# Router stage in a new order, the common expert branch last in the program, head loops two ahead

**Profile.** One profiled execution on the slowest core, in us unless ns is written; L12 is line 12 of the kernel. 1 busy time (PEld: TensorE's weight loads), 2 busy tenths in 40 slices (PEclk: granted clock), 3 DMA queues, 4 the chain that ended last, 5 costly groups with the idle time before them and its releaser, 6 DMA issues. The chain is left out here.

```text
span 2160.2 us, 26271 instructions
## 1 busy us (share of the span) xinstructions
PE 2077.1 (96%) x9730; PEld 1310.0 (61%) x9731; DVE 569.1 (26%) x1247; ACT 398.1 (18%) x769; POOL 6.1 (0%) x23
## 2 busy tenths in 40 slices
PE   8999999999999999999999899999999999999999
PEld 7678333333343343333333677878888886888888
DVE  4633111111111111111111366221000794220001
ACT  3431121211212111222111122220000222210000
POOL 0000000000000000000000000000000000000000
PEclk9998899999999999999999899999999999999999
DMA  8254799999989988999999733524444433324420
GB/s 319 80 189 169 291 422 422 421 422 422 406 343 412 422 368 347 422 422 422 422 422 422 284 112 115 195 79 155 147 148 154 169 123 117 117 99 155 156 78 20
DMA packets 78301, 562.24 MB, mean 260 GB/s; under 512 B 8832, under 2 KB 9216, under 8 KB 10144
## 3 DMA queue, kind: packets, MB, share of 16 engines
q1 hardware_dynamic: 77328, 554.94, 64.7%
q0 software_dynamic: 912, 6.42, 0.7%
HBM read 557.14 MB, written 4.19 MB: 260 GB/s over the span
## 5 line engine op out<-in xcount | busy, mean ns | idle before, releaser
L424 PE MATMUL bank<-xn,ring 128*128 128x256 f32 x2144 | 469.5, 380 | 5.6 <-DVE xn L1614 5.0
L771 PE MATMUL bank<-ring,B 128*64 128x512 f32 x1920 | 431.9, 599 | 22.4 <-DMA ring<-in_stream 20.3
L424 PEld LDWEIGHTS bank<-xn,ring 128*128 128x128 f32 x2144 | 407.4, 190 | 64.8 <-issue 9.7
L1163 ACT ACTIVATE B<-bank 128x512 f32<-128x512 f32 (+3 forms) x294 | 152.7, 530 | 1211.9 <-PE bank L424 424.2
L771 PEld LDWEIGHTS bank<-ring,B 128*64 128x64 f32 x1920 | 131.1, 137 | 301.1 <-issue 229.9
L790 PE MATMUL bank<-ring,B 128*64 128x512 f32 x960 | 212.6, 596 | 0.0
L1080 PE MATMUL bank<-B,ring 128*128 128x256 f32 x704 | 155.2, 379 | 0.0
L1080 PEld LDWEIGHTS bank<-B,ring 128*128 128x128 f32 x704 | 134.1, 190 | 17.9
L790 PEld LDWEIGHTS bank<-ring,B 128*64 128x64 f32 x960 | 66.3, 137 | 124.9 <-issue 124.9
L1897 DVE TENSOR_TENSOR B<-bank,mbias 128x512 f32<-128x512 f32 x34 | 23.5, 691 | 406.2 <-PE bank L756 406.2
L424 PE MATMUL bank<-xg,ring 128*128 128x256 f32 x416 | 99.1, 394 | 9.7 <-DMA ring<-in_stream 9.7
(11 more groups left out here) (309 smaller groups left out, 1488.8 us busy)
## 6 DMA issues: line engine op xcount, KB each, us to landing
ring<-in_stream SPq DMA_DIRECT2D x524, 1024.0 KB, 15.8
mem_kv<-ring POOLq DMA_DIRECT2D x2, 1024.0 KB, 7.1
B<-mem_kv POOLq DMA_DIRECT2D x2, 1024.0 KB, 6.4
xT<-in_x SPq DMA_DIRECT2D x1, 1024.0 KB, 5.0
ring<-in_mem SPq DMA_DIRECT2D x1, 1024.0 KB, 17.9
mem_kv<-xg POOLq DMA_DIRECT2D x1, 1024.0 KB, 4.2
xg<-mem_kv POOLq DMA_DIRECT2D x1, 1024.0 KB, 5.1
out_y<-xT SPq DMA_DIRECT2D x4, 256.0 KB, 2.3
```

The costliest lines, as they stand in the source:

```text
L424: mm = pe.matmul(dst[:, m, :], tile(u, m * C + k), rhs[:, k, :], start=(k == 0), stop=(k == C - 1))
L771: mm = pe.matmul(PS[4 + kind][NARROW * h:NARROW * (h + 1), :], xs[:, k % 4, NARROW * (k // 4):NARROW * (k // 4 + 1)], ring[:, expert_slot( ...
L1163: return act.activation(out_, in_, fn, **kw)
```

**Old kernel.**

| | before |
|---|---|
| median of 3 runs | 2160.8 us |
| profiled execution | 2162.02 us, span 2160.2 us |
| TensorE matmul busy | 2077.1 us (96%) |
| VectorE busy | 569.1 us (26%) |
| ScalarE busy | 398.1 us (18%) |
| read from HBM | 557.14 MB, mean 260 GB/s |
| granted clock, mean | 0.991 |

**Task.**

```python
def moe_ffn(xn, w_router, b_router, ...):
    logits = xf @ w_router + b_router
    top_v, top_i = lax.top_k(logits, TOP_K)
    gates = softmax(top_v)
    ...                     # each expert e on the tokens that chose it:
    ((u + 1.0) * glu) @ w_down[e] + b_down[e]

def cross_attn(hn, memn, wq, wk, wv, q_gain, k_gain, wo):
    q = rmsnorm((hn @ wq).reshape(bsz, t_len, C_HEADS, C_HEAD_DIM), q_gain)
    ...
    p = softmax(q @ k * C_HEAD_DIM ** -0.5)
    return (p @ v) @ wo

for l in range(2):
    h = h + mixer(rmsnorm(h))
    h = h + cross_attn(rmsnorm(h), rmsnorm(mem), ...)
    h = h + swiglu(rmsnorm(h), ...)
```

**Patch.** Four things are changed. In the router stage the statistic is put inside the second half of the router's products, the counting products come ahead of half of the transposes, ScalarE's exponentials come ahead of its copies of the tokens, and VectorE computes the gates after the flag. The two branches of the expert stage change places under the opposite condition, and the first gather of tokens goes into each branch, with preloading products between its steps. The spread of a norm's scale stands behind product 13 of the unit's 16, where it stood behind product 15. In the head loops ScalarE and VectorE work two heads ahead, and in cross attention the scores of the first two heads stand ahead of the last query unit.

```diff
-                stationary(u, dst, xg, gained(n), {(0, 7): lambda: stat(n), (1, 6): lambda: spread(n)})
+                stationary(u, dst, xg, gained(n), {(0, 7): lambda: stat(n), (1, 4): lambda: spread(n)})
...
+                    elif k == 3:
+                        stat(1)
                     mm = pe.matmul(PS[5][:, tk * E:(tk + 1) * E], xg[:, k, tk * P:(tk + 1) * P], wr[:, k, :],
                                    start=(k == 0), stop=(k == C - 1))
             mm.then_inc(S["rout_mm"], 1)
-            stat(1)
-            for g in range(4):
+
+            def tokens_major(g):
...
+            tokens_major(0)
+            tokens_major(1)
             pe.wait_ge(S["mask_ready"], 1)
...
+            tokens_major(2)
+            tokens_major(3)
+            preload((0, 1, 2, 3))
...
+            def first_tokens():
+
+                pe.wait_ge(S["tok_ready"], 4)
+                pick_tokens(0, 0)
+                gates_major()
+                preload((4, 5))
+                turn_tokens(0, 0)
+                preload((6, 7))
+                pe.wait_ge(S["gt_ready"], 1)
...
-            pick_tokens(0, 0)
-            turn_tokens(0, 0)
-            with pe.If(most < WIDE + 1):
+            with pe.If(most > WIDE):
+                first_tokens()
+                with pe.Fori(0, E) as e:
+                    for b in range(BLOCKS):
+                        pe.wait_ge(M["xs_ready"], nth(e * BLOCKS + b, 0))
+                        wide_pass(e * BLOCKS + b, e, b == BLOCKS - 1)
...
+            with pe.Else():
+                first_tokens()
                 with pe.Fori(0, E) as e:
                     pe.wait_ge(M["xs_ready"], nth(e, 0))
...
-            with pe.Else():
-                with pe.Fori(0, E) as e:
-                    for b in range(BLOCKS):
...
+                first = 12 + 4 * l
+                for j in range(3):
+                    query(j)
+                    if j:
+                        head_sum(4 * l + j - 1, PS[5])
...
+                score(first, two(2)).then_inc(S["score_mm"], 1)
+                head_sum(4 * l + 2, PS[5])
+                score(first + 1, two(3)).then_inc(S["score_mm"], 1)
+                query(3)
...
+                heads(first, 4, score, output, begun=True, turned=last_sum)
+                output_linear(c_o, co[l], (S["o_ready"], first, 2))
...
                 exps(first)
+                exps(first + 1)
                 for a in range(first, first + count):
-                    if a + 1 < first + count:
-                        exps(a + 1)
                     if fill:
                         fill(a)
...
                     f(pT[:, a % 2, :, :], two(6 + a % 2), ACT.Copy).then_inc(S["pT_ready"], 1)
+                    if copied:
+                        copied(a)
+                    if a + 2 < first + count:
+                        exps(a + 2)
                     act.wait_ge(S["o_mm"], a + 1)
...
+            f(small[:, 24:25], V("eps6"), ACT.Exp)
+            act.wait_ge(S["lg_ready"], 2)
+            for tk in range(2):
+                last = f(exr[:, tk, :], lg[:, tk, 0:E], ACT.Exp, bias=gs[:, tk:tk + 1])
+            last.then_inc(S["gex_ready"], 1)
             act.wait_ge(S["std_ready"], DEVS[1] + 2)
             for g in range(4):
                 act.wait_ge(S["tok_mm"], g + 1)
...
+                def last_deviation(a):
+                    if a == first:
+                        act.wait_ge(S["cqstat_mm"], 4 * l + 4)
+                        f(rq[:, 6:8], PS[0][:, T + 6:T + 8], ACT.Sqrt, scale=1.0 / T, bias=V("eps6"))\
+                            .then_inc(S["cqstd_ready"], 1)
...
                 maxima(first)
+                maxima(first + 1)
+                divide(first)
                 for a in range(first, first + count):
-                    if a + 1 < first + count:
-                        maxima(a + 1)
-                    divide(a)
                     if between:
                         between(a)
+                    if a + 1 < first + count:
+                        divide(a + 1)
+                    if a + 2 < first + count:
+                        maxima(a + 2)
...
             dve.tensor_copy(flag[:, :], cnt[:, 0:1]).then_inc(S["flag_ready"], 1)
+            link(dve.tensor_reduce(gs[:, 2:4], exr[:, :, :], AX, ALU.add))
+            link(dve.reciprocal(gs[:, 2:4], gs[:, 2:4]))
+            tt(G[:, :, 0:E], exr[:, :, :], along(gs[:, 2:4], E), ALU.mult).then_inc(S["lg_ready"], 1)
```

More of the change, by code:

```diff
@@ L481, in part_linear, with heads @@
                     mm.then_inc(S["units_done"], 1)
-            def heads(first, count, score, output, fill=None, fill_sum=None):
+            def heads(first, count, score, output, fill=None, fill_sum=None, begun=False, turned=None):
                 def scores(a):
@@ L500, in outputs @@
                     mm.then_inc(S["pT_mm"], 1)
+                    if turned:
+                        turned(a)
                     if a + 2 < first + count:
@@ L508, in outputs @@
                     output(a, two(4 + a % 2)).then_inc(S["o_mm"], 1)
-                scores(first)
-                scores(first + 1)
+                if not begun:
+                    scores(first)
+                    scores(first + 1)
                 for a in range(first, first + count):
@@ L675, in _ @@
                 for k in range(C):
-                    pe.wait_ge(S["xg_ready"], C + k + 1)
-                    if tk == 0 and k == 0:
-                        pe.wait_ge(S["router_loaded"], 48)
+                    if tk == 0:
+                        pe.wait_ge(S["xg_ready"], C + k + 1)
+                        if k == 0:
+                            pe.wait_ge(S["router_loaded"], 48)
+                    elif k == 3:
+                        stat(1)
                     mm = pe.matmul(PS[5][:, tk * E:(tk + 1) * E], xg[:, k, tk * P:(tk + 1) * P], wr[:, k, :],
@@ L690, in _, with preload @@
                 mm.then_inc(S["tok_mm"], 1)
-            for c in range(C):
-                mm = pe.matmul(PS[c // 2][:, (c % 2) * T:(c % 2 + 1) * T], tb("ident"), xT[:, c, :],
-                               start=(c % 2 == 0), stop=False, skip_group_check=True)
+            def preload(chunks):
+                for c in chunks:
+                    pe.matmul(PS[c // 2][:, (c % 2) * T:(c % 2 + 1) * T], tb("ident"), xT[:, c, :],
+                              start=(c % 2 == 0), stop=False, skip_group_check=True)
+            tokens_major(0)
+            tokens_major(1)
             pe.wait_ge(S["mask_ready"], 1)
@@ L701, in _, with gates_major @@
             mm.then_inc(S["cnt_mm"], 1)
[L702 to L705, removed]
+            tokens_major(2)
+            tokens_major(3)
+            preload((0, 1, 2, 3))
+            def gates_major():
+                pe.wait_ge(S["lg_ready"], 3)
+                for tk in range(2):
+                    mm = pe.transpose(PS[7][0:E, tk * P:(tk + 1) * P], G[:, tk, 0:E], tb("ident"))
+                mm.then_inc(S["gt_mm"], 1)
+            def first_tokens():
[6 more added lines that the diff above has]
+                pe.wait_ge(S["gt_ready"], 1)
             def select_T(n, frees):
@@ L858, in _ @@
             pe.wait_ge(S["flag_ready"], 1)
-            pe.wait_ge(S["tok_ready"], 4)
-            pe.wait_ge(S["gt_ready"], 1)
             most = pe.value_load(flag[0:1, 0:1], min_val=0, max_val=T)
-            pick_tokens(0, 0)
-            turn_tokens(0, 0)
-            with pe.If(most < WIDE + 1):
+            with pe.If(most > WIDE):
[4 more added lines that the diff above has]
+                        wide_pass(e * BLOCKS + b, e, b == BLOCKS - 1)
+                pe.wait_ge(M["y_ready"], E * BLOCKS + 1)
+                pe.wait_ge(M["selT_ready"], E * BLOCKS + 1)
+                scatter_halves(E * BLOCKS, 0)
+                scatter_halves(E * BLOCKS, 1)
+            with pe.Else():
+                first_tokens()
                 with pe.Fori(0, E) as e:
@@ L1007, in cross, with query @@
                 cq, c_o = AT[f"cq{l}"], AT[f"co{l}"]
-                for j in range(4):
+                def query(j):
                     if j >= 2:
@@ L1014, in cross @@
                         stationary(cq + j, two(j % 2), xn, normed(cross_norm(l)) if j == 1 else None)
[L1015 to L1022, removed]
                 def score(a, bank):
                     h = (a - 12) % 4
-                    pe.wait_ge(S["cq_raw"], 4 * l + 4)
+                    pe.wait_ge(S["cq_raw"], 4 * l + h + 1)
                     for b in range(2):
@@ L1040, in output, with last_sum, head_sum @@
                     return mm
[L1042 to L1046, removed]
+                first = 12 + 4 * l
[3 more added lines that the diff above has]
+                        head_sum(4 * l + j - 1, PS[5])
+                if l == 0:
+                    pe.wait_ge(S["kv_back"], 32)
+                else:
+                    pe.wait_ge(S["kn_ready"], 4)
+                    pe.wait_ge(S["cv_ready"], 8)
```

(72 more changed lines are left out.)

**Estimate beforehand.** TensorE, busy 2077.1 of 2160.2 us, was taken to bound the kernel, leaving only idle gaps to win. The sum 2160.8 - 9 - 1.5 + 1 - 5.5 - 2 - 1 = 2142.8 us gave 2143 us, range 2133 to 2154.

**After the run.** Run time went down by 0.89%.

The changed kernel takes 2141.32 us (median of 4 runs, 2140.47 to 2142.28) against 2161.06 us before; the ratio is 0.9911, 95% interval 0.9896 to 0.9926, so it is 19.7 us faster. The predicted time, 2143 us, was 1.7 us off, in good part by luck: the traces show that it came out so for partly other reasons.

A forecast was written before the change was run, and what follows sets the result against it.

The forecast's parts named there:

- TensorE bounds the kernel; only its idle gaps can be won back: Whole kernel: TensorE is busy 2077.1 of 2160.2 us, so the change can only win back its idle gaps.
- The flag comes about 6 us earlier: Ahead of the expert loop: exponentials off the chain, earlier statistic and gates behind the flag bring the flag about 6 us sooner.
- Jump at the head: the first loop product about 1 us later: Loop entry: the moved jump eats 4 to 9 us; first loop product 1 us later, within 4 us either way.
- The loop itself only shifts: Expert loop: it only shifts in time; no gain or loss was counted inside it.
- At the exit 9 us go, and 1 to 2 us more: Behind the expert loop: with no jump left, 9 us of issue waits go, perhaps 1 to 2 us more from long-running products.
- 5.5 us in the cross attentions, 1 us in the other head loops: Attention: waits for probabilities covered, for transposed ones partly, about 1.5 us per stage left; 5.5 us won, other head loops 1 us.
- 0.4 us on each of five waits for xn, 2 us: Norms: the spread two products earlier gives about 0.4 us on each of TensorE's five waits for xn, 2 us.
- -9.5 us for branches and router stage: Router stage and branches: -9 and -1.5 us at the loop's exit, +1 us for the later first loop product.
- -7.5 us for cross attention and spread: Cross attentions and norms: -5.5 us from covered waits for probabilities, -2 us from the earlier spread.
- -1 us for the other head loops: Head loops outside the cross attentions: 1 us won.

**Why the prediction was right, and which of its steps failed.**

The time was right because errors of opposite sign cancelled, which is luck. The kernel became 19.7 us faster for this main reason: the new router stage (13.2 us, by putting it back while the common branch stands first) and the cross attentions with the earlier spread (12.0 us from the sparse attention to the end in the two traces; 6.4 and 1.9 us when the head loops and the spread were put back one at a time) outweigh the exchange of the branches, which as built costs 9.9 us: with the branches alone put back the kernel took 2131.5 us instead of 2141.3 us. Some 4 us more, ahead of the router stage, could not be put down to any edit.

- **"TensorE bounds the kernel; only its idle gaps can be won back"**: held. Its matmul busy time changed by 4 us, the span by 21 us.
- **"The flag comes about 6 us earlier"**: held in direction; it came 4.9 us earlier, counted from the first router product.
- **"Jump at the head: the first loop product about 1 us later"**: in absolute time it came 4.1 us earlier, because the stretch ahead of the router stage was 4.8 us shorter; counted from the first router product it came 0.7 us later, which is near the size given. With the branches alone put back it comes 7.5 us earlier than that. The jump stalls TensorE for 4.07 us ahead of the first gather, and its granted clock averages 0.70 there instead of 1.00, so that the gather takes 3.68 instead of 1.94 us.
- **"The loop itself only shifts"**: this step failed. The second pass begins with a new stall of 5.40 us, and its first 64 products then take 16.76 us, where the same pass takes 13.95 us with the old order. So the loop became 2.4 us longer, although its start is faster than before (granted clock 1.00 from 226 to 242 us, 0.87 before). The stall needs the jump across the uncommon branch with the gather behind it: it goes when that branch is left out (2129.4 us), when the old order is put back (2131.5 us), or when the gather stands ahead of the branch (2134.3 us). That it is a fetch of code is argued: a packet of the instruction queue runs within it, but with the old order one also runs where the second pass starts without a stall.
- **"At the exit 9 us go, and 1 to 2 us more"**: the exit is 8.9 us shorter, so the two stalls were read well, but they were counted as a gain of the exchange. The jump there costs only 2.1 us once the router stage is in its new order (2131.5 us with that jump, 2129.4 us without the uncommon branch): one stall of 4.14 us is left, and without it TensorE waits 2.1 us for VectorE and runs at a lower clock somewhat later (1.7 us). The 1 to 2 us more did not come: these 1.7 us took their place.
- **What turned the sign**: in the kernel before, with the gather ahead of the jump, the exchange alone wins 8.6 us (2153.2 against 2161.8 us), some 4 us of it ahead of the edit. Two things differ in the changed kernel. The gather was moved from ahead of the branch into it: with the gather put ahead of the branch and the branches left exchanged, the time falls from 2141.3 to 2134.3 us, 7.0 of the 9.9 us. And the exchange has less to win at the exit, where the old order now stalls once (4.14 us) and not twice (4.26 and 4.66 us): even with the gather ahead it wins nothing (2134.3 us, with runs from 2131.6 to 2138.7 us) against the 2131.5 us of the old order.
- **"5.5 us in the cross attentions, 1 us in the other head loops"**: with all head loops put back the kernel took 2147.8 us, so together they are worth 6.4 us, as predicted. By the trace it is 7.2 us and 0.9 us, less 1.7 us behind the loop. The mechanism held in part: TensorE's waits for probabilities, 3.6 us in the two cross attentions, are gone, and those for transposed ones fell from 4.7 to 3.5 us; the table loads rose from 58 to 62, two per stage as foreseen.
- **"0.4 us on each of five waits for xn, 2 us"**: undersized by the trace. The waits went from 5.0 us to none, and with the spread put back they returned with 4.6 us. The median itself became only 1.9 us longer, so the size stays open between the two.
- **Not foreseen**: some 4 us of the 4.8 us ahead of the router stage. The kernel before with its branches alone exchanged, whose code is the same up to there, also reached the router stage at 194.7 us instead of 198.8 us, with the granted clock at 1.00 from 163 to 172 us where the profile of before has 0.68.

The prediction's -9.5 us for branches and router stage became -4.1 us in the traces (from the first router product to the first scores of the sparse attention); its -7.5 us for cross attention and spread became -12.0 us; its -1 us for the other head loops stands against -4.8 us ahead of the router stage.

The Trainium skill, page "Runtime: NRT & Kernel Launch", section "Instruction fetch mechanics", says that a taken branch whose target lies outside the pages that the engine holds "forces a DMA fetch of the target page before execution can continue". The trace agrees: stalls of 4 to 5 us (4.07 us at the head in the changed kernel, 4.26 us at the exit in the kernel before) stand where the program jumps across the uncommon branch, and packets of the instruction queue run there. The second stall behind the loop, 4.66 us in the kernel before, stands three products behind the jump, in code without one. The same section of the Trainium skill says that code is refilled in blocks of 16 KiB; 0.77 MB in 47 packets agrees.

Open stays why the loop stalls at its second pass when the gather is inside the branch, and why one of the two stalls behind the loop goes with the new router stage. A shift of the code by 128 instructions left the stall of the second pass in place (2141.1 us against 2141.3 us); other shifts were not tried. Of the time saved, the share ahead of the router stage is read from single profiles; the runs of the kernel before spread from 2155.4 to 2166.9 us.

**What to carry to other kernels.**

A jump across a large block of code cost a stall at both places tried here, so ask what the engine would have done in that time: put it where the engine waits anyway, and not ahead of work that others wait for. Here the gather put ahead of the jump took 7.0 us off the changed kernel. And an exchange that wins in one program need not win in the next: it won 8.6 us in the kernel before and nothing in the new one, even with the gather ahead, where the stalls that it was to remove had shrunk. When a sum of gains comes out right, undo the parts one by one all the same: one of these parts was a loss, and taking it back alone is 9.9 us faster than the whole change.

**What the runs showed of the hardware.**

- A stall that waits for nothing visible can come at the back edge of a loop, in its second pass alone: 5.40 us, with one packet of the instruction queue within it; from 260 to 1190 us, the rest of the loop, that queue moves none.
- The same jump at the exit cost two stalls (4.15 and 4.91 us) with the old router stage and one (4.14 us) with the new.
- A stall costs more than its length: behind one of 4.07 us the eight products of the gather took 3.68 us, and 1.94 us where the granted clock was 1.00.
- With the same code up to the router stage, the granted clock from 163 to 172 us was 0.68 in one profile and 1.00 in another, with 30 and 43 products in these 9 us.
